# Second expert matrix loaded from ScalarE's DMA queue, first one from SyncE's

## The edit

SyncE's loop keeps only the four units of w1. The two units of w2 of an expert are asked for by ScalarE, at the head of its work for that expert, after a wait until all twelve slots of the expert before have been read. Sizes, slots, semaphores of arrival and the arithmetic stay.

```diff
             def expert_loads(e, it):
-                for j, (s, n) in enumerate(UNITS):
+                for j, (s, n) in enumerate(UNITS[:KT // W1_ROWS]):
                     sp.wait_ge(sem("expert_slot_used"), it * RING + (s + n))
-                    src = w1[bass.ds(e, 1), j] if s < KT else w2[bass.ds(e, 1), j - KT // W1_ROWS]
-                    sp.dma_start(ring[:, s * SLOT:(s + n) * SLOT], src.rearrange("e p c -> p (e c)")).then_inc(sem(f"slot_full{s}"), 16)
+                    sp.dma_start(ring[:, s * SLOT:(s + n) * SLOT], w1[bass.ds(e, 1), j].rearrange("e p c -> p (e c)")).then_inc(sem(f"slot_full{s}"), 16)
...
             act.wait_ge(sem("passes_ready"), 1)
             npass = act.value_load(passes_i, min_val=1, max_val=MAX_PASS)
 
+            w2 = a["w2"][0].rearrange("e (s p o) c -> e s p (o c)", p=P, o=W2_ROWS)
             with act.Fori(0, npass) as p:
                 with act.Fori(0, PAIRS) as pair:
                     pt = p * PAIRS + pair
                     for u in range(2):
+                        act.wait_ge(sem("expert_slot_used"), 2 * RING * pt + (1 + u) * RING)
+                        for j, (s, n) in enumerate(UNITS[KT // W1_ROWS:]):
+                            act.dma_start(ring[:, s * SLOT:(s + n) * SLOT], w2[bass.ds(2 * pair + u, 1), j].rearrange("e p c -> p (e c)")).then_inc(sem(f"slot_full{s}"), 16)
                         act.wait_ge(sem("glu_ready"), 2 * pt + (u + 1))
```

More of the change, by code:

```diff
@@ L561, in _ @@
             w1 = a["w1"][0].rearrange("e (s p o) c -> e s p (o c)", p=P, o=W1_ROWS)
-            w2 = a["w2"][0].rearrange("e (s p o) c -> e s p (o c)", p=P, o=W2_ROWS)
             def expert_loads(e, it):
-                for j, (s, n) in enumerate(UNITS):
+                for j, (s, n) in enumerate(UNITS[:KT // W1_ROWS]):
                     sp.wait_ge(sem("expert_slot_used"), it * RING + (s + n))
-                    src = w1[bass.ds(e, 1), j] if s < KT else w2[bass.ds(e, 1), j - KT // W1_ROWS]
-                    sp.dma_start(ring[:, s * SLOT:(s + n) * SLOT], src.rearrange("e p c -> p (e c)")).then_inc(sem(f"slot_full{s}"), 16)
+                    sp.dma_start(ring[:, s * SLOT:(s + n) * SLOT], w1[bass.ds(e, 1), j].rearrange("e p c -> p (e c)")).then_inc(sem(f"slot_full{s}"), 16)
             expert_loads(0, 0)
```

## The computation

```python
def moe_ffn(xf, router_w, router_b, w1, b1, w2, b2):   # xf: 288 x 1024
    ...
    def expert_block(args):                 # one block of tokens, one expert e
        xb, e = args
        hcat = xb @ w1[e] + b1[e]           # w1[e]: 1024 x 2048, 8 MB
        x_glu = jnp.minimum(hcat[:, ::2], SWIGLU_LIMIT)
        x_lin = jnp.clip(hcat[:, 1::2], -SWIGLU_LIMIT, SWIGLU_LIMIT)
        g = x_glu * jax.nn.sigmoid(SWIGLU_ALPHA * x_glu) * (x_lin + 1.0)
        return g @ w2[e] + b2[e]            # w2[e]: 1024 x 1024, 4 MB
    ...
```

## Where the time went without the edit

| what | value |
|---|---|
| time, median of 3 runs | 1345.98 us (1345.67 to 1348.22) |
| time of the profiled execution, its span | 1346.33 us, 1344.5 us |
| TensorE busy | 1261.1 us (94%) |
| ScalarE busy | 231.9 us (17%) |
| moved by DMA | 476.09 MB, mean 354 GB/s |
| of it on the queue of SyncE (q1) | 471.41 MB, 86.0% of 16 engines' span |
| units of expert weights | 192 of 2048 KB, median 21.8 us from issue to landing |
| chain that ended last | PE 47%, DMA 45% (44% the expert units) |

### Its profile

The page is one execution under the profiler, slowest core; times in us unless marked ns, Lnnn a source line. Parts: engine busy times, 40 slices in busy tenths (PEclk is TensorE's granted clock), DMA queues, the critical chain, the costliest instruction groups (busy, mean ns, idle before and its releaser), DMA issues.

```text
span 1344.5 us, 14984 instructions
## 1 busy us (share of the span) xinstructions
PE 1261.1 (94%) x5831; PEld 549.3 (41%) x5831; DVE 394.1 (29%) x732; ACT 231.9 (17%) x488; POOL 76.6 (6%) x62
## 2 busy tenths in 40 slices
PE   6999998888989999999999999999999999999996
PEld 4776664754443333333333333333333333333332
DVE  2478421445432132121221212222121222212123
ACT  3013432324210111101110110101011010111102
POOL 0000030532500000000000000000000000000000
PEclk9999987789989999999999999999999999999998
DMA  8597965407349999999999999999999999999992
GB/s 275 185 321 272 317 210 167 184 17 256 131 188 396 429 429 429 427 429 429 429 428 428 427 429 428 429 429 427 428 429 428 428 429 429 427 429 429 429 428 101
DMA packets 79431, 476.09 MB, mean 354 GB/s; under 512 B 7673, under 2 KB 41621, under 8 KB 52557
## 3 DMA queue, kind: packets, MB, share of 16 engines
q1 hardware_dynamic: 77388, 471.41, 86.0%
q0 software_dynamic: 688, 2.62, 0.6%
q10 hardware_dynamic: 1328, 1.70, 0.4%
HBM read 468.47 MB, written 7.24 MB: 354 GB/s over the span
## 4 chain that ended last, share of the span: by engine, by line
PE 47%; DMA 45%; DVE 3%; ACT 2%; issue 1%; POOL 1%; SPq 0%; DVEq 0%; ACTq 0%; POOLq 0%
DMA ring<-in_w 44%; PE ps L1942 15%; PE ps L1491 9%; PE ps L1978 5%; PE ps L1769 3%; PE ps L1900 2%; PE ps L1529 1%; PE ps L1561 1%; DMA ring<-in_cache_win_v 1%; PE ps L1884 1%; PE ps L1703 1%; PE ps L1505 1%; PE ps L1892 1%; PE ps L1802 1%; PE ps L1715 1%
## 5 line engine op out<-in xcount | busy, mean ns | idle before, releaser
L1942 PE MATMUL ps<-ring,own 128*64 128x512 f32 x2048 | 452.7, 594 | 24.8 <-DMA ring<-in_w 24.8
L1942 PEld LDWEIGHTS ps<-ring,own 128*64 128x64 f32 x2048 | 147.6, 137 | 311.7 <-issue 250.6
L1978 PE MATMUL ps<-ring,own 128*64 128x512 f32 x1024 | 226.8, 595 | 5.9 <-ACT own L927 5.9
L1416 DVE TENSOR_SCALAR own<-ps 128x512 f32<-128x512 f32 x32 | 22.1, 692 | 657.4 <-PE ps L1942 657.4
L1491 PE MATMUL ps<-own,ring 128*128 128x288 f32 x512 | 131.6, 411 | 0.6 <-issue 0.6
L1978 PEld LDWEIGHTS ps<-ring,own 128*64 128x64 f32 x1024 | 73.1, 137 | 137.0 <-issue 137.0
L1491 PEld LDWEIGHTS ps<-own,ring 128*128 128x128 f32 x512 | 95.9, 191 | 30.6 <-issue 4.3
L923 ACT ACTIVATE own<-own 128x512 f32<-128x512 f32 x32 | 20.2, 630 | 452.0 <-DVE own L1416 452.0
L1900 PE MATMUL ps<-own 128*128 128x512 f32 (+1 forms) x192 | 96.0, 625 | 0.0
L933 ACT ACTIVATE own<-ps 64x512 f32<-64x512 f32 x64 | 37.9, 593 | 229.9 <-PE ps L1978 229.1
L1900 PEld LDWEIGHTS ps<-own 128*128 128x128 f32 (+1 forms) x192 | 31.0, 186 | 64.8 <-issue 64.8
(11 more groups left out here) (319 smaller groups left out, 978.2 us busy)
## 6 DMA issues: line engine op xcount, KB each, us to landing
ring<-in_w SPq DMA_DIRECT2D x192, 2048.0 KB, 21.8
ring<-in_w_in SPq DMA_DIRECT2D x16, 1024.0 KB, 6.2
ring<-in_cache_win_k SPq DMA_DIRECT2D x16, 1024.0 KB, 6.8
ring<-in_cache_win_v SPq DMA_DIRECT2D x16, 1024.0 KB, 6.6
ring<-in_w_out SPq DMA_DIRECT2D x6, 1024.0 KB, 10.5
ring<-in_state_ssm SPq DMA_DIRECT2D x8, 512.0 KB, 6.8
out_ssm_sample<-ring SPq DMA_DIRECT2D x8, 512.0 KB, 4.0
own<-in_x_prompt SPq DMA_DIRECT2D x1, 1024.0 KB, 5.2
```

Source lines behind the costliest of these rows:

```text
L1416: nc.vector.tensor_scalar(xg, hid[:, :, 0], LIMIT, None, ALU.min).then_inc(sem("glu_ready"), 1)
L1942: last = nc.tensor.matmul(ps[C * half:C * half + C, 1 + m, :], xT[:, k, C * u:C * u + C], slot(k)[:, D * half + 512 * m:D * half + 512 * m ...
L1978: last = nc.tensor.matmul(ps[C * half:C * half + C, 4, :], gT[:, (k % 4) * P + C * (k // 4):(k % 4) * P + C * (k // 4) + C], slot(KT + k / ...
```

## Measured

The edit cost 0.64% of the run time.

The changed kernel takes 1354.8 us (median of five runs, 1353.1 to 1357.0), the kernel before 1345.8 us beside it: ratio 1.0064, 95% interval 1.0048 to 1.0079, 9.0 us slower. The profiled execution of after took 1357.03 us with a span of 1355.0 us and is the slowest of its five; the spans of the others lie between 1351.3 and 1353.0 us. So the difference of the two profiles (10.5 us) is here 1.5 us more than that of the medians.

What follows compares the result with a forecast made beforehand. The prediction took DMA to set the pace in the expert loop (share 1.01 at 428 GB/s). It summed 1346 + 5 (late start) + 5 (order at the end) = 1356 us, 8 times in 10 between 1349 and 1361 us.

Steps and rivals of the forecast that it cites:

- A second queue adds no bandwidth: Expert loop: with all engines full at 428 GB/s, only when bytes start and their landing order can change; no gain.
- The queues share about equally: Last expert's loads: with equal shares w2 takes about half of 9 us ahead of the fourth w1 unit, one unit.
- The start, 5 us: Loop head: expert 0's w2 asked for near 399 us; 9.8 us move in, about 4 and 0.5 fit idle time; +5 us.
- The order at the end, 5 us: Last expert: one w2 unit passes ahead of the fourth w1 unit, whose landing ends the kernel; +5 us, once.
- ScalarE asks about 1.3 us after the last w2 matmul: Each expert's end: w2 requests go out about 1.3 us after the last w2 matmul, behind the copy out of PSUM.
- The steady cycle stays at 29.4 us: Middle of the expert loop: a cycle is still six units, 29.4 us, so the order costs only once.
- ScalarE's asking delays nothing else: ScalarE in the expert loop: issuing the w2 requests holds up no other work; no term in the sum.
- The way to a faster kernel that the forecast named: 900 us of loads: two queues hide gaps, 428 to 437 GB/s saves 19 us, giving 1337 us; chance of faster 0.08.

## Review

### Why the prediction was right in its sum, and what it missed

Forecast were 1356 us, slower, from two one-off terms of 5 us: the first expert's w2 starts late, and at the end w2 passes ahead of the w1 unit that TensorE needs. Measured were 1354.8 us, 9.0 us more than before.

The main cause is that asking for w2 on a second queue loses time at both ends of the stream of weights, some 5 us each in the profiled run, and in between nothing that can be told from zero. The profiled run of the changed kernel, 10.5 us longer than that of the kernel before, divides as follows:

- The last byte of the weights lands at 1324.2 us instead of 1318.5, 5.7 us later. Of this, 0.7 us is a loop that began later (first w1 matmul at 400.6 instead of 399.9 us), and 5.0 us is lost near the start: from 440 to 1300 us DMA moved 428 to 429 GB/s in both kernels.
- The last expert's fourth w1 unit lands 8.0 us ahead of the last byte instead of 9.7, since part of w2 now passes ahead of it: 1.7 us.
- TensorE comes to this unit at 1319.3 us, 3.1 us after it landed at 1316.2, where before it waited for it.

By time, the end is the surer half: with ScalarE asking for w2 only in experts 4 to 27 the kernel took 1347.0 us (ratio 1.0009, 0.9999 to 1.0018), with ScalarE asking from expert 4 to the last 1352.2 us (1.0044, 1.0030 to 1.0057). So the end costs some 5 us also where the start is as before. From there to the changed kernel's 1354.8 us (1.0064, 1.0048 to 1.0079) are 2.6 us for the first four experts; these two intervals overlap, so that neither 2.6 nor 5 us is settled by time. A kernel with the start changed and the end as before was not run.

Point by point:

- **"A second queue adds no bandwidth": right.** DMA moved 428 GB/s at a share of 1.01 from 616 to 1300 us before and after. The Trainium skill, page "DMA: Bandwidth & Descriptors", section "Issuing engines are not separate DMA queues", says that DMAs started by different engines run on the same 16 DMA engines and interleave; the trace agrees, with the same 428 GB/s either way.
- **The queues share about equally: right.** Of two w2 units asked for together in expert 30, the second landed 9.7 us after the first (1291.2 and 1300.9 us), twice the 4.9 us that a unit takes alone. The Trainium skill, same page, section "Queues, rings and completion order", says that each DMA engine goes round-robin between the queues that have work; the 9.7 us agree.
- **The start, 5 us: right in size in the profiled run, but it is not the first w2 alone.** The 5.0 us above are what was forecast: two units of 4.9 us, less the 4 us by which the stream resumes sooner and 0.5 us of a later gap. What the forecast left out is that asking for each expert's w2 only after the whole expert before opens a gap of its own: on one queue this late asking alone cost some 3 us (1347.8 beside 1344.7 us, ratio 1.0020), with DMA at a share of 0.42 from 425 to 430 us. In the changed kernel the late bytes of the first w2 fill that gap. So the two losses don't add, and undoing one of them exposes the other: with the first w2 early again the kernel still took 1353.1 us (1.0063), with shares of 0.81 and 0.63 from 420 to 430 us.
- **The order at the end, 5 us: the time is there, but this is the step whose mechanism missed.** The forecast had the kernel end by the landing of the last expert's fourth w1 unit, put back by one unit of w2. In the profiled run the order put it back by 1.7 us only, and TensorE didn't wait for it. TensorE was late from its last long wait two experts earlier, behind which sixteen matmuls took 6.58 instead of 3.65 us, as the clock had fallen: a cost that the forecast did not have. In other kernels the order itself cost more, 5.5 us with ScalarE asking from expert 4 on and 3.6 us with the first w2 early (there the unit landed 6.1 us ahead of the last byte), and in both TensorE awaited the unit. That the end still came to about 5 us in the profiled run (1.7 and 3.1) is partly luck.
- **ScalarE asks about 1.3 us after the last w2 matmul: it asked sooner.** The last two requests went out at 1308.9 and 1309.4 us, 0.2 and 0.7 us after the matmuls' end at 1308.7, while the copies out of PSUM ran and not behind them.
- **The steady cycle stays at 29.4 us: right.** Four experts took 117.5 us, from the wait at 907.8 us to that at 1025.3. The trace adds what was not forecast, one wait of 3 to 4 us in about four experts in place of small ones in each, with the same 25 us of waits in all.
- **"ScalarE's asking delays nothing else": right.** ScalarE was busy 231.8 us, beside 231.9 us before.

The way to a faster kernel that the forecast named, two queues that hide gaps between transfers and raise the rate to 437 GB/s, did not come: the rate did not move from 428.

### What to carry to other kernels

Where, as here, one stream of loads keeps all DMA engines full and is in the order of use, a second queue for a part of it brings no bandwidth and changes only when bytes are asked for and in which order they land. In the middle of this long loop that cost nothing that could be told from zero; at the end it cost what went ahead of the load that is needed first (1.7 to 5.5 us here, where a unit takes 4.9). Late requests cost here only near the start, where the queue ran dry; count each hole there in the trace, since a loss may be filling a hole that opens once the loss is taken away. To see whether a loss is made per cycle or at the ends, change the middle of the loop alone and compare.

### What the hardware showed that was not expected

The granted clock fell around single waits of TensorE, most of those of 2.7 us and more. Windows of the changed kernel around its last long wait, about 3.3 us:

```profile
1246.00:1257.00 11.00, 11.00 (x54) 3.58 (x50) 0.00 (x0) 1.19 (x2) 0.00 (x0) 1.00 1.01 429
1257.00:1260.40 3.40, 0.09 (x2) 0.00 (x0) 0.00 (x0) 0.00 (x0) 0.00 (x0) 0.87 1.01 429
1260.40:1264.00 3.60, 3.59 (x10) 1.13 (x12) 0.00 (x0) 0.00 (x0) 0.00 (x0) 0.50 0.99 423
1264.00:1268.00 4.00, 4.00 (x13) 1.20 (x10) 0.96 (x2) 0.23 (x1) 0.00 (x0) 0.71 1.02 434
```

TensorE was busy throughout up to 1257 us, idle for 3.3 us, and then ran at a granted clock of 0.50, which is 1.2 of 2.4 GHz, before it came back to full. This cost 2.9 us there (6.58 for 3.65 us of matmuls). Five other waits of this kernel, of 2.74 to 3.97 us, had 5.2 to 5.4 us of matmuls behind them. The length of a wait alone doesn't tell: after 3.11 us at 1025 us the matmuls took their 3.65 us. With the first w2 early again, they took 5.35 us after a wait of 1.95 us at 845 us, and 3.65 us after one of 3.87 us at 1258 us. Before the change no wait of the loop was over 1.24 us, and the matmuls behind the waits took at most 3.68 us. In the middle of the loop the lost time is made up, since DMA sets the pace; behind the last wait it goes into the time. That it makes the profiled run the slowest of its five is argued from this one trace and was not tested.
